# Another order for the mixers' states, the expert selection and the last block's small products, with two rows broadcast through DRAM

## What was changed

VectorE now runs GLA's chunk states after SSD's elementwise work, and TensorE issues the products that feed them after `rT`, `xt`, `bt`, `decl`, `rb`, `fA`, `bc`, `fB`; the third modulation product (`ada_rows(3)`) comes first of these. The gain row and the gate row are stored to DRAM and read back with a broadcast by GpSimd's queue, in place of TensorE's products. In the selection, the bias products stand ahead of the first gather, the transposes of positions and gates behind the first gate-and-up chunks, the normalisation of the gates off the way to the gather, and the list of ids is made before the first SwiGLU. Half of the down biases is added in the first item, the other half and the last block's scatters stand between the last block's pairs of gate-and-up chunks.

```diff
@@ -173,20 +173,21 @@
...
        ("at2", "dve")]
-    + [(f"att{i}", "dve") for i in range(4)] + [(f"ds{n}", "dve") for n in range(NCK)]
-    + [("fA0", "act"), ("fA1", "act")]
+    + [(f"att{i}", "dve") for i in range(4)] + [("ar3", "act")]
     + [(f"rT{i}", "dve") for i in range(3)] + [(f"xt{i}", "dve") for i in range(4)] + [("bt", "act")]
-    + [("decl", "act")] + [(f"rb{i}", "dve") for i in range(4)] + [("ar3", "act"), ("fB", "act")]
-    + [(f"bc{i}", "dve") for i in range(2)] + [("at3", "dve")] + [(f"sds{n}", "dve") for n in range(NCK - 1)]
+    + [("decl", "act")] + [(f"rb{i}", "dve") for i in range(4)] + [("fA0", "act"), ("fA1", "act")]
+    + [(f"bc{i}", "dve") for i in range(2)] + [("fB", "act"), ("at3", "dve")]
+    + [(f"ds{n}", "dve") for n in range(NCK)] + [(f"sds{n}", "dve") for n in range(NCK - 1)]
     + [("og0", "dve"), ("og1", "dve"), ("ar4", "act"), ("oy", "dve")]
...
        ("cB", "dve"), ("ar5", "act")]
-    + [("lgs", "act"), ("g2r", "act"), ("lg", "dve"), ("at5", "dve"), ("pos", "dve"), ("cnt", "dve"), ("start", "dve"), ("pgT", "dve"), ("it0", "dve"),
+    + [("lgs", "act"), ("at5", "dve"), ("lg", "dve"), ("pos", "dve"), ("cnt", "dve"), ("start", "dve"), ("pgT", "dve"), ("it0", "dve"),
        ("ids", "dve")]
...
-BANK_OF = {"g2r": 0, "cB": 2, "ar5": 1, "lgs": 2, "lg": 3, "at5": 3, "pos": 0, "cnt": 1, "pgT": 2, "start": 0, "it0": 2, "ids": 2}
+BANK_OF = {"cB": 2, "ar5": 1, "lgs": 2, "at5": 3, "lg": 0, "pos": 3, "cnt": 2, "start": 2, "pgT": 2, "it0": 2, "ids": 2}
...
@@ -442,6 +443,9 @@
...
         g2row, g5row = proj[:, 768:1280], proj[:, 1280:1792]
+        g5low = mixT[2 * NE:3 * NE, 2:4, :].rearrange("p k t -> p (k t)")
+        g2_dram, g5_dram = (nc.dram_tensor(n_, (D,), F32).ap()
+                            for n_ in ("norm_gain", "last_gate"))
...
@@ -688,12 +692,29 @@
...
+            pool.wait_ge(S("g2_ready"), 1)
+            pool.dma_start(g2_dram.rearrange("(k p) -> p k", p=P), g2, allow_slow_non_contiguous=True
+                           ).then_inc(S("g2_stored"), 16)
+            pool.wait_ge(S("g2_stored"), 16)
+            pool.wait_ge(S("s5_done"), 1)
+            for h in range(2):
+                pool.dma_start(g2row[64 * h:64 * h + 64, :], g2_dram[512 * h:512 * (h + 1)].unsqueeze(0).to_broadcast([64, 512])
+                               ).then_inc(S("g2row_in"), 16)
             pool.wait_ge(S("ssd_done"), 1)
...
+            pool.wait_ge(S("g5_ready"), 1)
+            pool.dma_start(g5_dram.rearrange("(k p) -> p k", p=P), mod[:, 40:48, 0], allow_slow_non_contiguous=True
+                           ).then_inc(S("g5_stored"), 16)
+            pool.wait_ge(S("g5_stored"), 16)
+            for h in range(2):
+                pool.dma_start(g5row[64 * h:64 * h + 64, :], g5_dram[512 * h:512 * (h + 1)].unsqueeze(0).to_broadcast([64, 512])
+                               ).then_inc(S("g5row_in"), 16)
+            pool.dma_start(g5low, g5_dram[0:512].unsqueeze(0).to_broadcast([NE, 512])).then_inc(S("g5row_in"), 16)
...
@@ -899,8 +920,8 @@
...
             ins.then_inc(S("Cg_ready"), 1)
-            for i in range(2):
-                copy_out(f"fA{i}", fA[:, i].rearrange("p f n -> p (f n)"), bank(f"fA{i}"))
+            ring.wait_filled(act, "at2")
+            copy_out("ar3", ada_sb[3], bank("ar3")[:, 0:256])
             ring.wait_filled(act, "bt")
...
@@ -913,8 +934,8 @@
...
                                      ACT.Exp).then_inc(S("ecr_ready"), 1)
-            ring.wait_filled(act, "at2")
-            copy_out("ar3", ada_sb[3], bank("ar3")[:, 0:256])
+            for i in range(2):
+                copy_out(f"fA{i}", fA[:, i].rearrange("p f n -> p (f n)"), bank(f"fA{i}"))
             act.wait_ge(S("seg_ready"), 1)
...
@@ -948,8 +969,6 @@
...
             copy_out("lgs", lgs, bank("lgs")[:, 0:NLAT])
-            act.wait_ge(S("s5_done"), 1)
-            copy_out("g2r", g2row, bank("g2r"))
             warm(ACT.Exp)
...
@@ -1344,23 +1363,6 @@
...
                     f"att{h}", "dve")
-            for n in range(NCK - 1):
-                j = n // 2
-                ring.wait_filled(dve, f"ds{2 * j + 1}")
-                for d in range(2):
-                    b_ = bank(f"ds{2 * j + (n + d) % 2}")[:, 256 * (n % 2):256 * (n % 2 + 1)]
-                    chunk_ = n if d == 0 else (3 - n if n < 4 else 11 - n)
-                    dst = Srun[:, d, :] if n < 3 else SM[:, d, n - 3, :]
-                    prev = Srun[:, d, :] if n <= 3 else SM[:, d, n - 4, :]
-                    if n == 0:
-                        ins = v.tensor_copy(dst, b_)
-                    else:
-                        ins = v.scalar_tensor_tensor(dst, prev, gdec[:, d, chunk_:chunk_ + 1], b_, ALU.mult, ALU.add)
-                link(ins)
-                if n % 2 == 1 or n == NCK - 2:
-                    for name in (f"ds{2 * j}", f"ds{2 * j + 1}"):
-                        ring.release(dve, name, "dve")
-            dve.sem_inc(S("SM_ready"), 1)
             for i in range(3):
...
@@ -1406,6 +1408,23 @@
...
+            for n in range(NCK - 1):
+                j = n // 2
+                ring.wait_filled(dve, f"ds{2 * j + 1}")
+                for d in range(2):
+                    b_ = bank(f"ds{2 * j + (n + d) % 2}")[:, 256 * (n % 2):256 * (n % 2 + 1)]
+                    chunk_ = n if d == 0 else (3 - n if n < 4 else 11 - n)
+                    dst = Srun[:, d, :] if n < 3 else SM[:, d, n - 3, :]
+                    prev = Srun[:, d, :] if n <= 3 else SM[:, d, n - 4, :]
+                    if n == 0:
+                        ins = v.tensor_copy(dst, b_)
+                    else:
+                        ins = v.scalar_tensor_tensor(dst, prev, gdec[:, d, chunk_:chunk_ + 1], b_, ALU.mult, ALU.add)
+                link(ins)
+                if n % 2 == 1 or n == NCK - 2:
+                    for name in (f"ds{2 * j}", f"ds{2 * j + 1}"):
+                        ring.release(dve, name, "dve")
+            dve.sem_inc(S("SM_ready"), 1)
             def ssd_states(first, last):
...
@@ -1490,6 +1509,8 @@
...
             link(v.tensor_scalar(ms, lgb[:, :, 32], 1.0 / D, EPS, ALU.mult, ALU.add), "ms_ready")
+            mod_out(5, 6)
+            dve.sem_inc(S("g5_ready"), 1)
             dve.wait_ge(S("r2_ready"), 1)
...
@@ -1517,10 +1538,6 @@
...
             link(v.tensor_reduce(zsum, gate, AX.X, ALU.add))
-            link(v.reciprocal(zsum, zsum))
-            link(mul(gate, gate, zsum.unsqueeze(2).to_broadcast([P, 2, NE])))
-            mod_out(5, 6)
             ring.wait_filled(dve, "pos")
...
@@ -1594,21 +1611,23 @@
...
             link(v.tensor_scalar(nb[w3, 1:2], nb[w3, 0:1], 0.0, None, ALU.is_gt), "nb_ready")
+            link(v.reciprocal(zsum, zsum))
+            link(mul(gate, gate, zsum.unsqueeze(2).to_broadcast([P, 2, NE])), "gate_ready")
             link(add(nb[w3, 5:6], nb[w3, 0:1], con("own", 3 * NE)[:, 0:1]))
             link(sub(nb[w3, 6:7], nb[w3, 5:6], con("first", 3 * NE)))
-            ring.wait_emptied(dve, "g2r")
+            dve.wait_ge(S("g2row_in"), 32)
             gathered(1)
...
             turned(1)
-            ring.wait_filled(dve, "pgT")
-            emptied(v.tensor_copy(posgT, bank("pgT")[2 * NE:3 * NE, :]), "pgT")
             link(v.tensor_scalar(Et[w3, :], con("items", 3 * NE), nb[w3, 2:3], None, ALU.subtract))
...
             link(mul(Eb[wp, :], Et[wp, :], Em[wp, :]))
+            ring.wait_filled(dve, "pgT")
+            emptied(v.tensor_copy(posgT, bank("pgT")[2 * NE:3 * NE, :]), "pgT")
             link(add(Em[w3, :], Em[w3, :], con("pair", 3 * NE)), "E_ready")
...
@@ -1625,21 +1644,18 @@
...
             dve.sem_inc(S("gt_ready"), 1)
-            swiglu(1)
-            gathered(2)
+            dve.wait_ge(S("bias_in"), 48)
+            dve.wait_ge(S("rows_cleared"), 1)
+            dve.wait_ge(S("g5row_in"), 48)
+            w64 = slice(2 * NE, 3 * NE)
+            mul(bdn[w64, 0:512], bdn[w64, 0:512], g5low)
+            mul(bdn[w64, 512:1024], bdn[w64, 512:1024], g5row[w64, :]).then_inc(S("bdn_ready"), 1)
             ring.wait_filled(dve, "ids")
...
             dve.sem_inc(S("ids_ready"), 1)
+            swiglu(1)
+            gathered(2)
             turned(2)
-            dve.wait_ge(S("bias_in"), 48)
-            dve.wait_ge(S("rows_cleared"), 1)
-            dve.wait_ge(S("g5_full"), 1)
-            w64 = slice(2 * NE, 3 * NE)
-            mul(bdn[w64, 0:512], bdn[w64, 0:512], psum[w64, 0, :])
-            v.tensor_copy(g5row, psum[:, 1, :]).then_inc(S("g5_copied"), 1)
-            dve.wait_ge(S("g5_copied"), 1)
-            mul(bdn[w64, 512:1024], bdn[w64, 512:1024], g5row[w64, :]).then_inc(S("bdn_ready"), 1)
             def block_of(it, more=True):
...
@@ -1891,30 +1907,7 @@
...
-            def chunk_at(n, d):
-                return divmod(n if d == 0 else (3 - n if n < 4 else 11 - n), 2)
-            ring.wait_emptied(pe, "kd1")
-            for j in range(NCK // 2):
-                pair = [start(f"ds{2 * j + h}") for h in range(2)]
```

(125 more changed lines are left out.)

## The computation

```python
m_l = _ada(cond_lat, ada_w, ada_b)              # six modulation rows
pl = _split_in(_modulate(_rmsnorm(x_lat, norm_mix_g), m_l[0], m_l[1]) @ w_in)
# ... s5, gla (chunk states of 64 tokens, two directions), ssd (the same with its own states), fourier
x_lat = x_lat + m_l[2] * (mix_l @ w_out)
h_l = _modulate(_rmsnorm(x_lat, norm_ffn_g), m_l[3], m_l[4])
# moe_ffn:
logits = h @ router_w + router_b
gates = softmax(top_4(logits))
for e in range(32):                             # tokens that chose e, gathered
    gu = xb @ w_gu[e] + b_gu[e]                 # 1024 x 2048
    act = (min(max(up, -7), 7) + 1) * min(gate, 7) * sigmoid(1.702 * min(gate, 7))
    y = act @ w_dn[e] + b_dn[e]                 # 1024 x 1024, weighted by the gate, scattered back
x_lat = x_lat + m_l[5] * f_l
return rmsnorm(x_lat, final_g)
```

## The kernel as it stood

| what | value |
|---|---|
| time, median of 3 | 1216.23 us (1211.83 to 1217.15) |
| the profiled execution | 1215.77 us, its span 1213.9 us, mean granted clock 0.992 |
| TensorE busy | 1141.8 us, 94% of the span |
| VectorE, ScalarE, GpSimd busy | 388.5, 124.9, 45.5 us |
| read from HBM | 450.13 MB, 373 GB/s over the span |
| GB/s in slices 7 to 12 of 40 (30.3 us each) | 298, 404, 277, 308, 380, 430 |
| bias products of an item, L2162 | 8 products, 1.09 us at 258.82 us |
| SwiGLU of an item on VectorE, L1578 to L1585 | 2.8 us before the transposes at 308.86 us wait for it |
| store and reload of 256 KB through DRAM on the GpSimd queue | 4.9 and 3.0 us from issue to landing |

### Profiler output for the unedited kernel

The page is one execution under the profiler, slowest core; times in us unless marked ns, Lnnn a source line. Parts: engine busy times, 40 slices in busy tenths (PEclk is TensorE's granted clock), DMA queues, the critical chain, the costliest instruction groups (busy, mean ns, idle before and its releaser), DMA issues.

```text
span 1213.9 us, 15782 instructions
## 1 busy us (share of the span) xinstructions
PE 1141.8 (94%) x6285; PEld 471.8 (39%) x6286; DVE 388.5 (32%) x838; ACT 124.9 (10%) x219; POOL 45.5 (4%) x80
## 2 busy tenths in 40 slices
PE   4999989999999999999999999999999999999996
PEld 2467867844333333333333333333333333333322
DVE  1799988232222222222222222222222222222212
ACT  3233442120000000000000000000000000000001
POOL 1224020000000000000000000000000000000000
PEclk9899999999999999999999999999999999999999
DMA  9838777967999999999999599999999999999993
GB/s 364 250 90 109 204 282 298 404 277 308 380 430 428 429 429 428 429 427 429 429 428 429 219 431 430 427 429 429 427 431 428 428 430 426 430 428 430 429 425 167
DMA packets 52494, 452.87 MB, mean 373 GB/s; under 512 B 9316, under 2 KB 18066, under 8 KB 27762
## 3 DMA queue, kind: packets, MB, share of 16 engines
q1 hardware_dynamic: 47712, 445.78, 88.6%
q0 software_dynamic: 2512, 4.97, 2.6%
q10 hardware_dynamic: 2242, 1.73, 0.5%
HBM read 450.13 MB, written 2.33 MB: 373 GB/s over the span
## 4 chain that ended last, share of the span: by engine, by line
PE 53%; DMA 39%; DVE 5%; SPq 1%; issue 1%; ACT 0%; DVEq 0%; POOL 0%; ACTq 0%; POOLq 0%
DMA arena<-in_exp_w_gu_dram 38%; PE psum L2185 23%; PE psum L2205 9%; PE psum L1748 6%; PE psum L1684 3%; PE psum L2056 2%; DMA arena<-in_ada_w_dram 2%; PE psum L2174 1%; PE psum L1709 1%; PE psum L2162 1%; PE psum L1840 1%; SPq L567 1%; DVE small L1582 1%; DVE small L1585 1%; DVE small L1578 1%
## 5 line engine op out<-in xcount | busy, mean ns | idle before, releaser
L2185 PE MATMUL psum<-arena,small 128*64 128x512 f32 x2080 | 461.8, 596 | 32.2 <-DMA arena<-in_exp_w_gu_dram 32.2
L2185 PEld LDWEIGHTS psum<-arena,small 128*64 128x64 f32 x2080 | 143.1, 137 | 347.7 <-issue 282.6
L2205 PE MATMUL psum<-arena,small 128*64 128x512 f32 x1056 | 234.2, 595 | 0.0
L1578 DVE TENSOR_SCALAR small<-psum 128x512 f32<-128x512 f32 x33 | 22.8, 692 | 444.4 <-PE psum L2185 444.4
L2205 PEld LDWEIGHTS psum<-arena,small 128*64 128x64 f32 x1056 | 73.7, 137 | 155.6 <-issue 155.6
L967 ACT ACTIVATE small<-small 128x512 f32<-128x512 f32 x33 | 20.8, 630 | 825.5 <-DVE small L1578 825.5
L1020 DVE TENSOR_TENSOR small<-psum,features 128x512 f32<-128x512 f32 x33 | 22.8, 691 | 242.6 <-PE psum L2205 242.6
L1748 PE MATMUL psum<-features,arena 128*128 128x256 f32 (+1 forms) x240 | 77.6, 484 | 0.0
L2174 PE MATMUL psum<-small 64*128 64x512 f32 x264 | 74.0, 639 | 0.8 <-DVE small L1020 0.8
L2146 PE MATMUL psum<-features,ext 128*64 128x512 f32 x264 | 63.9, 606 | 1.2 <-DVE ext L1591 1.2
L1748 PEld LDWEIGHTS psum<-features,arena 128*128 128x128 f32 x240 | 45.8, 192 | 29.3 <-issue 25.9
(11 more groups left out here) (368 smaller groups left out, 780.9 us busy)
## 6 DMA issues: line engine op xcount, KB each, us to landing
arena<-in_exp_w_gu_dram SPq DMA_DIRECT2D x126, 2048.0 KB, 23.3
arena<-in_exp_w_dn_dram SPq DMA_DIRECT2D x64, 2048.0 KB, 21.5
arena<-in_ada_w_dram SPq DMA_DIRECT2D x24, 1024.0 KB, 9.8
arena<-in_w_in_dram SPq DMA_DIRECT2D x8, 1024.0 KB, 11.0
arena<-s_lags POOLq DMA_DIRECT2D x16, 128.0 KB, 9.7
arena<-in_w_out_dram SPq DMA_DIRECT2D x2, 1024.0 KB, 15.9
const<-in_exp_w_gu_dram SPq DMA_DIRECT2D x1, 2048.0 KB, 16.0
features<-in_exp_w_gu_dram SPq DMA_DIRECT2D x1, 2048.0 KB, 13.2
```

The source lines that it names most:

```text
L1578: v.tensor_scalar(eg2, gu[:, :, :, 0], LIMIT, None, ALU.min).then_inc(S("gclip_ready"), 1)
L2185: ins = mm(psum[q, b_, :], hg[:, c % 4, c // 4, :], slot(c)[:, at_:at_ + 512] if w is None else w[:, at_:at_ + 512], start=False, stop=(c ...
L2205: ins = mm(psum[q, 3, :], aT[:, j % 4, j // 4, :], slot(8 + c)[:, 1024 * a + 512 * h:1024 * a + 512 * (h + 1)], start=(j == 0), stop=(j == ...
```

## Measured

The kernel now needs 0.51% more time.

The changed kernel takes 1221.49 us (median of 18 runs, 1217.06 to 1224.37) against 1215.31 us (median of 18, 1211.83 to 1217.15): a ratio of 1.0051, 95% interval 1.0042 to 1.006. It is slower by half a per cent. The profiled span went from 1213.9 to 1220.0 us.

A forecast was written before the change was run, and what follows sets the result against it. TensorE was to bound the kernel up to about 320 us, then the weights' transfers at 429 to 430 GB/s. Savings of 6.5 us early and 1.8 at the end, 8.3 less half a microsecond, gave 1208.5 us, range 1203.5 to 1214.

The forecast's parts named there:

- The sum: Before 320 us: four stretches removed from TensorE's way, 1.5, 0.6, 1.0 and 3.4 us, together 6.5 us.
- the gain row's products: Before 320 us: 1.58 us of TensorE products go, but a ScalarE copy hidden under them remains, saving 0.6 us.
- a danger: Before the first SwiGLU: the gate row's store and reload hold VectorE; 8 us late gives 1217 us; no separate chance.
- The link from TensorE to the stream: Up to about 320 us: TensorE frees the transfers' slots, so time gained there moves the whole weight stream forward.
- The states behind SSD's work: GLA's states on VectorE: moved behind SSD's work, they give back 1.5 us of TensorE's time; VectorE is the next limit.
- Around the gather and in the first item: Selection and first item: bias products fill the gather wait, 1.0 us; gate row's products go, biases and ids fill SwiGLU's wait, 3.4.
- The tail: Last block: 3.63 and 1.92 us of bias and scatter leave the way, the last pair ends 0.9 later; 1.8 us remain saved.
- the SwiGLU wait: Last block: 2.8 us of SwiGLU, hidden before by bias and scatter, become visible behind the last gate-and-up pair.

## Review

### Why the prediction was wrong

I forecast 1208.5 us, 7.7 us less than the 1216.23 us first measured for the kernel before; the comparison gave 1221.49 against 1215.31 us, 6.2 us more.

**The main cause: a store of 1024 single elements beside weights that were just in time.** The kernel before spreads the gain row by 1.58 us of TensorE products. The change stores it from 128 partitions, eight 4-byte elements each, to DRAM and loads it back. The store moves 4 KB, took 12.7 us, and while it was in flight the rate of all transfers fell from 426 to 158 GB/s and from 331 to 180 in two windows of 5 us. The output projection's weights, two loads of 1 MB, then landed 22.2 us after their issue (the median of the two) in place of 15.9. The first of them is the one that TensorE needs first. Before, it was issued at 209.75 us and landed 15.0 us later, 1.4 us before TensorE reached it at 226.12 us; now it took 21.5 us. TensorE waited 5.09 us, its granted clock fell to 0.66 in the next window, and its next 48 products took 12.02 us in place of 10.52: 6.6 us in all. Three runs show it. The kernel before with the gain row through DRAM alone waited 8.00 us at that place and took 1223.67 us. The changed kernel with the gain row alone back on TensorE waited for nothing there and took 1214.31 us. The changed kernel with the same 4 KB stored from eight rows of 512 bytes had the store landed in 5.4 us and took 1214.74 us. So it is neither the new order, nor the queue, nor the broadcast loads, but the shape of the store. A fourth run issued the element-wise store only at 234.29 us, behind the projection's first columns: the wait for the weights was gone, the rate fell to 82 and 242 GB/s where it had been 426 and 433, and the time was 1219.65 us, since now the row itself came late. What the store would cost where nothing waits stays open.

The Trainium skill, page "DMA: Bandwidth & Descriptors", section "Rules for kernel authors", says that a last dimension that is not contiguous becomes one descriptor per element and should be rearranged; the times here agree with it, 12.7 us for the elements and 5.4 us for the rows, but the profile lists 32 small packets on GpSimd's queue from 205 to 220 us for either form and so does not show the descriptors. The same page, section "Issuing engines are not separate DMA queues", says that transfers from GpSimd and SyncE run on the same 16 engines and interleave; here the store on GpSimd's queue slowed loads on SyncE's.

**The step of the prediction that failed: I priced the removed products and left the transfer that replaced them at nothing.** The sum gave the gain row's products a saving of 0.6 us and their store and reload no price at all; the store's effect on the weights cost 6.6 us. I had named a danger, but the wrong store and the wrong victim: the gate row's store, and a late row that holds VectorE (8 us late would by that sum be 1216.4 us, and not the 1217 that stands there). That store took 11.5 us too, and its row was back in time. What mattered was what the gain row's store did to other transfers. The numbers needed were there: a load that lands 1.4 us before its use, and 404 GB/s in the slice of the profile from 212 to 243 us, which I left out when I wrote that the rates before 320 us were only 277 to 380. The 4.9 us that the table of times before gives for a store of 256 KB was no price either: it is the median of eight transfers of 32 KB, and from the first issue to the last landing they took 10.4 us (157.47 to 167.82).

**The link from TensorE to the stream was right, with the other sign.** I held that what TensorE gains or loses before about 320 us goes one for one into the weight stream. The first down products started 5.0 us later than before, and a transfer near the end was entered at 1134.23 and not 1129.27 us, 4.96 us later. (TensorE bounds for longer than I held: the chain of waits enters its first transfer of the stream at 469.40 us before and at 474.49 us after.) The 5.0 us are made up of 6.6 for the late weights and 0.7 for the states, less 2.4 around the gather; with the 1.1 us lost in the last block this is the 6.1 us by which the profiled spans differ. With the gain row back on TensorE the same two marks stand 2.6 and 2.4 us earlier than before, but 2.0 us of that lie ahead of everything that the change touches: GLA's scores start at 155.37 us in that execution and at 157.40 in that of the kernel before. Some 0.5 us are left as the gain of the rest.

**The states behind SSD's work: 1.5 us forecast, nothing came.** From GLA's scores to the sums of squares TensorE took 48.4 us (157.26 to 205.67) against 47.7 (157.40 to 205.08). Over all the traces the new order took 47.7 to 48.4 us in five executions and the old order 46.9 to 47.7 in three, so if anything it is slower. The third modulation product, now first, waits 1.03 us for its weights in the changed kernel, and VectorE stands idle 2.29 us until the transposes behind that product are done. The idle time was moved, not removed. No run tried this part alone.

**Around the gather and in the first item: 5.0 us forecast with the gain row's products, about 2.4 came.** From the last modulation product to the first down product it is 79.8 us after and 75.5 before; less the 6.6 us of the late weights it would be 73.2. The removed products were real savings: the gain row's alone are worth about 1.0 us, as this stretch takes 74.1 us with them back. But with the small products moved away TensorE stood idle 0.64 and 0.85 us between the first gather and the gate-and-up products; the granted clock read 0.66 from 265 to 270 us, where the kernel before has 1.00, and the first 16 of these products took 5.35 us in place of 3.65. The 0.85 us and these 1.70 us are about what is missing of the 5.0. Of five profiled executions of this order four had the products at 5.35 us and one at 3.65, so the loss at the lower clock does not always come, and that the moved products cause it is argued, not shown. The transposes of positions and gates only changed their place, at 1.06 us in both kernels.

**The tail: 1.8 us saved was forecast, 1.1 us lost.** I had the SwiGLU wait right, at 2.8 us: with bias and scatter moved ahead TensorE stood idle 2.84 us. What I left out is the clock: it fell to 0.76 and then 0.56, the transposes took 1.13 us in place of 0.75, the spread of the gates 1.97 in place of 1.07, and the last down products 8.59 in place of 7.09. These 2.8 us turn the 1.8 saved into 1.0 lost. With those small products put back behind the last pair, the clock stayed at 1.00 and the last block was 3.2 us shorter in the trace. Undoing this and the gain row together gave 1211.39 us, ratio 0.9976 (0.9961 to 0.999), 2.9 us under the run with the gain row alone undone, and clear of the kernel before. The Trainium skill, page "TensorE: Matmul & The Clock Gate", Part 1, says that an idle engine runs at half its clock and that activity brings the full clock back; this profile agrees, with 0.56, little above the lower of the two levels (1.2 GHz, 0.50 of the full 2.4), in the 5 us behind the idle time and 1.00 in the next 5.

### What to carry to other kernels

A transfer has two prices: its own landing time, and what it takes from the transfers beside it. Before moving a few microseconds of compute into a small strided store, look at which load lands just in time in that stretch (here 1.4 us ahead of its use), and give the store contiguous rows. Small products that fill TensorE's wait for another engine are worth keeping where they are, since the wait they hide can also cost clock in the work behind it (2.8 us here); and a move of idle time from one engine's queue to another's should be followed to the next wait before it is counted as gain.

### What the runs showed of the hardware

- 4 KB stored as 1024 single elements took 12.0 to 13.1 us from issue to landing in four kernels, and the same 4 KB from eight rows 5.4 us. The gate row's store, of the same single-element form, took 11.2 to 14.0 us in five.
- The DMA share is no measure of such a fall: it read 1.20 at 158 GB/s and 0.80 at 180, while a clean stretch reads 1.01 at 426. From 205 to 220 us the packets of the weights' queue filled 100.7% of the engines' time with 3.88 MB, and 93.8% with 5.64 MB before. The GB/s column shows it.
- A TensorE wait of 2.84 us (with 0.75 us more behind it) was followed by a granted clock of 0.56, between the two levels of 1.2 and 2.4 GHz, over 5 us, and by 2.8 us of longer products. The same wait in two more kernels was followed by last down products of 8.42 and 9.71 us, where 7.09 is the time at the full clock.
